# Transposes of the next expert's token rows: placed between the two halves of an expert's up matmuls

## The edit

`turn_rows` of expert e + 1 is no longer called ahead of `up` of expert e, but inside it, after its 64 matmuls by W1 and ahead of its 64 matmuls by W3. The transposes of a layer's first expert stay ahead of everything.

```diff
@@ def up(l, e, par)
                 for w, b in ((W1, 2 + 2 * par), (W3, 3 + 2 * par)):
                     for m in range(4):
                         for k in range(KC):
                             for o in (0, 64):
                                 at_ = P * m + o
                                 last = nc.tensor.matmul(bank[o:o + 64, b, CAP * m:CAP * m + CAP],
                                                         weights(w[par])[:, k, at_:at_ + 64],
                                                         xgT[:, par, k, :], start=(k == 0), stop=(k == KC - 1))
+                    if w is W1 and e + 1 < NE:
+                        turn_rows(l, e + 1, (e + 1) % 3, (e + 1) % 2)
                 last.then_inc(up_done[l], 1)
@@ def own_tokens(l)
                 turn_rows(l, 0, 0, 0)
                 for e in range(NE):
-                    if e + 1 < NE:
-                        turn_rows(l, e + 1, (e + 1) % 3, (e + 1) % 2)
                     up(l, e, e % 2)
```

## The program it belongs to

```python
def hier_moe(x, w_group, b_group, w_expert, b_expert, w1, w3, w2):
    ...                       # top-1 group, then top-2 experts inside it; gate is (n, 16)
    for e in range(MOE_EXPERTS):
        hid = jax.nn.silu(x @ w1[e]) * (x @ w3[e])       # 1024 -> 512, twice: "up"
        y = y + gate[:, e:e + 1] * (hid @ w2[e])         # 512 -> 1024: "down"
    return y
```

## The kernel as it stood

| what | value |
|---|---|
| median of three executions | 1388.1 us (1379.23 to 1388.13) |
| span of the profiled execution | 1379.1 us (the fastest execution took 1379.23) |
| PE busy | 1211.7 us, 88% of the span |
| up matmuls (L1151) | 354.5 us in 8192 instructions |
| down matmuls (L1167) | 138.4 + 71.4 us in 1536 instructions |
| weight loads of the experts | 2 MB each, median 17.8 us (into `slot`) and 23.0 us (into `xT`) from issue to landing |
| all DMA | 283.73 MB, mean 206 GB/s |

### One profiled run, no edit

One profiled execution on the slowest core, in us unless ns is written; L12 is line 12 of the kernel. 1 busy time (PEld: TensorE's weight loads), 2 busy tenths in 40 slices (PEclk: granted clock), 3 DMA queues, 4 the chain that ended last, 5 costly groups with the idle time before them and its releaser, 6 DMA issues.

```text
span 1379.1 us, 30379 instructions
## 1 busy us (share of the span) xinstructions
PE 1211.7 (88%) x13325; PEld 764.5 (55%) x13325; DVE 466.6 (34%) x1136; ACT 279.9 (20%) x709; POOL 154.4 (11%) x211
## 2 busy tenths in 40 slices
PE   6987999959999999948999899898886999999990
PEld 4443445547777777714444444444546777777750
DVE  5668543250000000025345752347733000000006
ACT  2122342210000000012344532234310000000012
POOL 1211120010000000020122221111001000000003
PEclk9999999968999999979999999999976999999995
DMA  9200130069999999973000400121118999999945
GB/s 309 19 6 2 37 150 31 16 237 364 348 399 401 392 395 407 362 271 107 16 16 21 183 8 23 46 77 65 47 65 283 372 373 400 394 398 401 417 176 194
DMA packets 73427, 283.73 MB, mean 206 GB/s; under 512 B 20205, under 2 KB 21277, under 8 KB 65098
## 3 DMA queue, kind: packets, MB, share of 16 engines
q1 hardware_dynamic: 56190, 237.94, 44.9%
q0 software_dynamic: 9216, 31.11, 6.5%
q10 hardware_dynamic: 7884, 12.65, 2.6%
HBM read 257.20 MB, written 24.48 MB: 204 GB/s over the span
## 4 chain that ended last, share of the span: by engine, by line
PE 63%; issue 9%; DVE 7%; DMA 7%; POOL 2%; ACT 1%; POOLq 0%; SPq 0%; ACTq 0%; DVEq 0%
PE bank L1151 23%; PE bank L1167 11%; PE bank L853 9%; PE bank L1077 6%; DMA slot<-in_moe_w 5%; PE bank L1010 2%; PE bank L977 2%; PE bank L1136 2%; PE bank L986 2%; PE bank L1048 1%; DVE h L1962 1%; POOL slot L2115 1%; DMA arena<-normed_rows,arena 1%; DMA arena<-expert_rows,arena 1%; PE bank L876 1%
## 5 line engine op out<-in xcount | busy, mean ns | idle before, releaser
L1151 PE MATMUL bank<-arena,slot 128*64 128x96 f32 x8192 | 354.5, 248 | 12.8 <-issue 9.2
L1151 PEld LDWEIGHTS bank<-arena,slot 128*64 128x64 f32 x8192 | 345.9, 138 | 20.2 <-issue 13.5
L853 PE MATMUL bank<-slot,xT 128*128 128x512 f32 x512 | 236.7, 618 | 3.3 <-DVE stats L1699 2.2
L853 PEld LDWEIGHTS bank<-slot,xT 128*128 128x128 f32 x512 | 99.2, 199 | 121.9 <-issue 117.7
L1946 DVE TENSOR_TENSOR arena<-arena,bank 128x384 f32<-128x384 f32 x32 | 17.7, 555 | 404.3 <-ACT arena L1448 204.8
L1167 PE MATMUL bank<-slot,arena 128*32 128x512 f32 x1056 | 138.4, 600 | 0.9 <-issue 0.9
L1077 PE MATMUL bank<-slot,normed 128*128 128x512 f32 x208 | 95.4, 610 | 3.6 <-issue 1.3
L1448 ACT ACTIVATE arena<-bank 128x384 f32<-128x384 f32 x32 | 15.7, 490 | 393.8 <-PE bank L1151 393.8
L1167 PEld LDWEIGHTS bank<-slot,arena 128*32 128x32 f32 x1056 | 37.1, 111 | 69.8 <-issue 67.1
L2153 POOL DMA_INDIRECT arena<-normed_rows,arena x32 | 29.1, 908 | 412.0 <-PE bank L1136 377.8
L1167 PE MATMUL bank<-xT,arena 128*32 128x512 f32 x480 | 71.4, 594 | 0.0
(11 more groups left out here) (183 smaller groups left out, 1151.5 us busy)
## 6 DMA issues: line engine op xcount, KB each, us to landing
slot<-in_moe_w SPq DMA_DIRECT2D x86, 2048.0 KB, 17.8
xT<-in_moe_w SPq DMA_DIRECT2D x10, 2048.0 KB, 23.0
slot<-in_w_in_odd SPq DMA_DIRECT2D x6, 2048.0 KB, 13.1
slot<-in_w_in_even SPq DMA_DIRECT2D x3, 2048.0 KB, 13.1
expert_rows<-arena ACTq DMA_DIRECT2D x32, 192.0 KB, 10.3
slot<-in_w_out_even SPq DMA_DIRECT2D x2, 2048.0 KB, 11.6
normed_rows<-slot POOLq DMA_DIRECT2D x8, 512.0 KB, 2.9
expert_rows<-arena ACTq DMA_DIRECT2D x32, 128.0 KB, 8.2
```

What stands on the lines that cost most here:

```text
L853: last = nc.tensor.matmul(b[o:o + wide, 0:n], xT[:, k, P * t + o:P * t + o + wide], w[:, k, 0:n], start=(k == 0), stop=(k == KC - 1))
L1151: last = nc.tensor.matmul(bank[o:o + 64, b, CAP * m:CAP * m + CAP], weights(w[par])[:, k, at_:at_ + 64], xgT[:, par, k, :], start=(k == 0) ...
```

## Forecast, written ahead of the run

It took TensorE and the DMA engines as both full in the expert stages. The 30 moves net 0 us, and 0 to 3 us won cancels about 3 us lost: no change, 1387 us, range 1377 to 1395.

## Measured

Run time went up by 0.62%.

The kernel after the change took 1392.2 us (median of six executions, 1388.5 to 1394.9), the kernel before 1381.7 us (median of six, 1379.2 to 1388.1). The ratio is 1.0062 with a 95% interval of 1.0038 to 1.0086: slower by 5 to 12 us. The profiled executions show the same: spans of 1379.1 and 1388.6 us.

What follows compares the result with a forecast made beforehand.

Steps and rivals of the forecast that it cites:

- one of under 1%: Whole kernel: time within 1% of the kernel before, chance 0.87; faster by over 1% 0.06, slower by over 1% 0.07.
- The reading that DMA and TensorE are both full: Expert stages: PE busy 268.35 of 276 us and 278.91 of 294 us, DMA engines 0.99 and 0.95.
- the side from which a loss would come: Ahead of up: it asks for weights 1.06 us earlier, with no transposes filling the time while a late load lands.
- the two cancel: Expert stages: 0 to 3 us won on waits for gathered rows against about 3 us lost on waits for weights.
- up to 3 us won at the second set of transposes: Each layer's second set of transposes: up of expert 0 can go before its wait for gathered rows, winning 0 to 3 us.
- 3 us lost in three waits for weights: Three existing waits for weights, 3.5 us in total: each can grow by 1.06 us, about 3 us lost.
- The sum of zero: All 30 moves, 15 per layer: 1.06 us of transposes leaves the front of up and returns in its middle, 0 us.
- Its way to slower: Up's starts: the full load queue is late at half of 30, 16 x 1.06 = 17 us, 1405 us; over 1% slower 0.07.

## Review

### Why the prediction failed on the direction

**The main cause.** With full loads the weights decide when the up matmuls of expert 11 start, the last of each layer that wait for weights; TensorE's time that the change saves ahead of that point is not gained, and the time that it puts behind it is paid. What shows it is the pair of kernels with W2's loads cut to a quarter: there the same change took the kernel from 1371.8 to 1368.7 us, while with full loads it took it from 1381.7 to 1392.2 us. From the start of those up matmuls to the last down matmul the change costs 1.1 to 1.6 us in each layer with either loads (88.6 to 90.1 us with light ones, 88.7 and 89.0 to 90.2 and 90.1 us with full ones). From the first transposes to that start it gains 4.1 us in each layer with light loads (193.7 and 192.5 to 189.6 and 188.3 us), and with full loads nothing in the first layer and a loss of 3.0 us in the second (199.9 and 198.9 to 199.9 and 201.9 us). In the changed kernel TensorE waited 16.0 us for weights and not 3.5.

**Where the time went.** Of 9.5 us between the two profiles, 2.7 us lie behind the last wait of the two layers: from the start of expert 11's up matmuls to the last down matmul it took 90.22 and 90.10 us where it had taken 88.67 and 88.98. That is the 1.06 us of transposes that the wait no longer hides, and four broken ups at 0.15 us each (5.43 + 5.43 against 10.71). Another 3.0 us are a later landing of expert 11's weights in the second layer alone (201.91 us after the first transposes, where it was 198.89; the first layer shows 199.90 and 199.94). Of these, 2.2 us are a later start of that load, which is issued when the up matmuls of expert 9 end (176.98 us after the first transposes, where it was 174.80), and 0.8 us a longer way (24.89 and not 24.05 us). Expert 9 ended later because from the start of expert 7's up matmuls on TensorE had a third set of transposes to do and a half at the lower clock (7.15 and not 5.43 us). That doesn't settle it: with that gap filled and the clock kept up, expert 9 waited for its own weights and expert 11's landed at 201.5 us all the same, and with the transposes moved behind up, or with that and a late report, they landed at 198.5 and 198.9 us. The DMA engines were as busy as before, 1.01, and moved 385 and not 394 GB/s; why the first layer shows no such loss is open. A last 1.7 us arose after the first layer's experts, in work that the change does not touch, and is not explained. The 2.8 us ahead of the first transposes are no effect of the change: the program there is the same in the six kernels with full loads, and the first transposes started between 306.9 and 311.3 us.

**What held.** The change was called one of under 1% with a chance of 0.87, and it is 0.62%. The time, 1392.2 us, lies within the range of 1377 to 1395; that is in part luck, for the range was laid round 1388.1 us, the median of three executions, and six gave 1381.7. The reading that DMA and TensorE are both full was right, and so was the side from which a loss would come, late weights that the transposes no longer cover.

**The step that failed** is "the two cancel": up to 3 us won at the second set of transposes against 3 us lost in three waits for weights. Both sides were mis-sized, and for one reason. The prediction added up TensorE's time along the whole stage, as if each microsecond there reached the end. It does so only behind the last wait for weights. What was won ahead of it was waited for again: "issue" gaps in up fell from 9.2 to 1.1 us, and the waits for weights went from 3.5 to 16.0 us, in six places and not three. So the credit was worth nothing, and the debit was not 1.06 us for each of three waits but a whole 1.06 us and the breaks behind the last wait of each layer, 2.7 us in all, and a later landing ahead of it in the second layer, 3.0 us. The sum of zero, 30 x (1.06 - 1.06), also left out that an up in two halves is 0.15 us longer than one in a piece; with W2's loads cut to a quarter that was 4.5 us of busy time, though it did not lengthen the kernel. Its way to slower, loads late at half of the 30 starts for 1405 us, should have counted 15 and not 16 times 1.06 us; the loads were late at six.

**What the experiments took away from other reasons.** The fall of TensorE's clock behind a gap looked like a part of the loss: three first halves of up behind waits for weights took 7.15 us and not 5.43. With the gaps of experts 2, 7 and 11 filled by idle transposes only one such half was left, and the kernel still took 1391.5 us. With the transposes put back ahead of those three ups it took 1391.3 us, since the wait moved on to expert 9 (3.50 and 3.31 us). With the transposes behind up, and up reported before them, it took 1390.1 us, a part of the loss at most regained, since the clock fell at expert 11, behind the last wait, where it does cost (up matmuls of 12.41 and 13.62 us and not 10.89 and 11.19); reported 0.9 us later, 1392.3 us. Only fewer bytes made the loss vanish.

### What to carry to other kernels

Where loads of weights run at a full DMA share, find the last wait that they cause: what an engine does behind it counts in full, and what it saves ahead of it was not gained here, neither by the order of the work nor by filled gaps. Ahead of it order still matters where it moves the end of the work that frees a buffer and so starts the next load (2.2 us later here, and the landing 3.0 us later). Work that needs no weights (transposes of the next rows) belongs ahead of the matmuls that wait last, where it fills the wait; put behind that landing it is paid in full, 1.06 us a set here. Moving it back for the three ups that waited was not enough: that kernel took 1391.3 us, as the wait went to another expert. A short total of waits, 3.5 us here, does not say that the loads are on time: time saved elsewhere comes back as waits for them.

### What the runs showed of the hardware

TensorE's granted clock fell behind gaps of very different length. In the changed kernel a gap of 1.96 us ahead of expert 7 was followed by 3 us near half clock; these are windows around its end, the clock in the third column from the right:

```profile
437.00:438.00 1.00, 0.66 (x16) 0.67 (x18) 0.00 (x0) 0.00 (x0) 0.00 (x0) 1.00 0.94 399
438.00:441.00 3.00, 3.00 (x46) 3.00 (x44) 0.00 (x0) 0.00 (x0) 0.00 (x0) 0.53 1.01 424
441.00:442.00 1.00, 1.00 (x22) 1.00 (x20) 0.00 (x0) 0.00 (x0) 0.00 (x0) 0.71 1.04 438
```

0.53 is close to 1.2 of 2.4 GHz, and it comes nearly a microsecond after work has begun again at 437.34 us. Gaps of 2.33 and 3.85 us were followed by the same 7.15 us for a half, gaps of 2.40, 2.62 and 2.86 us were not (5.50 us). TensorE: Matmul & The Clock Gate of the Trainium skill (HAM oscillation) describes waits for DMA after which the engine starts again at the lower clock; the trace agrees that the clock falls with such waits, but here the work up to 438 us still ran at 1.00. Such a stretch need not cost the kernel time when a later wait takes it up: with the gaps filled the kernel took 1391.5 us, where the changed one took 1392.2. Behind the last wait it does: with the transposes behind up, the up matmuls of expert 11 took 12.41 and 13.62 us.

The gaps named "issue" in the middle of up, 9.2 us before, were 1.1 us after, 4.4 us with the W2 loads cut and none with both. They differ with the order of the instructions and with the load of the DMA engines; what they are, the profile doesn't say.
